# The order of VectorE's and ScalarE's work ahead of the pair products of an RWKV-7 mixer

### What does this kernel compute?

```python
def rwkv7_group(pb, ...):                     # pb = x @ w_in, columns of the second half
    pb = pb + (token_shift(pb) - pb) * mix
    r, k, v, xw, xa, xg = jnp.split(pb, B_SPLITS, axis=-1)
    w_log = -jax.nn.softplus(-(w0 + jnp.tanh(xw) @ w2)) - 0.5
    a = jax.nn.sigmoid(a0 + xa @ a2)
    g = jax.nn.sigmoid(xg) @ g2
    kk = l2_normalize(k * hp(k_k))
    k = k * (1.0 + (a - 1.0) * hp(k_a))
    y = rwkv7_scan(r, w_log, k, v, kk, a)
    ...                                       # group norm, bonus, gate

def step(state, inp):                         # of rwkv7_scan
    r_t, d_t, k_t, v_t, kk_t, a_t = inp       # d = exp(-exp(w_log))
    sa = jnp.einsum('bhvk,bhk->bhv', state, -kk_t)
    state = state * d_t[:, :, None, :] + sa[..., None] * (kk_t * a_t)[:, :, None, :] + v_t[..., None] * k_t[:, :, None, :]
    return state, jnp.einsum('bhvk,bhk->bhv', state, r_t)

# attention half: o = rms_norm(attention, norm_g) * (1 - lam_init)
```

### What was edited?

The two roots change places: on VectorE the attention's squares are summed ahead of the reading of kk's norm, and on ScalarE the attention's root comes ahead of kk's. On VectorE the attention product, the kk product, KR (its r half first, waiting for one decay, then its kk half) and betaT come ahead of the five operations that make N[4], the scaled k. The product with decay N[1] (betaT) waits for the third decay right before it. On ScalarE the copies of the attention's outputs come ahead of the copies of g and of v. The step numbers of `vector_step` and of the roots follow the new order.

```diff
--- before.py
+++ after.py
@@ -257,7 +257,7 @@
         moe_no = {st: n for n, st in enumerate(s for s in stages if s[0] == "E")}
 
 
-        roots = {"M0": ["kk", "attention", "group_norm0", "group_norm1"], "M1": ["qk0", "qk1", "qk2", "qk3", "gdn0", "gdn1", "gdn2", "gdn3"]}
+        roots = {"M0": ["attention", "kk", "group_norm0", "group_norm1"], "M1": ["qk0", "qk1", "qk2", "qk3", "gdn0", "gdn1", "gdn2", "gdn3"]}
         ROOT = {name: n + 1 for n, name in enumerate(x for st in stages for x in roots.get(st, []) + (["ln_M0", "ln_M0b"] if st == "M0" else ["ln_M1", "ln_M1b"] if st == "M1" else ["ln_" + st]))}
         LN_IN = {st: 16 * sum(4 if x[0] == "M" else 2 for x in stages[:i + 1]) for i, st in enumerate(stages)}
 
@@ -415,7 +415,7 @@
 
         STEP = {name: n + 1 for names in (
             ("lam_exp", "tanh_ready", "xg_ready", "g_copied", "v_copied", "bv_ready", "bonus_ready", "xk_ready"),
-            ("lam_sums", "kk_squared", "cum_ready", "k_ready", "kr_ready", "beta_ready", "factors_ready", "lam_rows"),
+            ("lam_sums", "kk_squared", "cum_ready", "kr_ready", "beta_ready", "k_ready", "factors_ready", "lam_rows"),
             ("rk_half", "rk_ready", "value_gated", "bias_gated", "gain_gated", "bonus_v", "bonus_out"),
             ("kk_norm", "g_done", "bv_done", "bonus_done", "xg2_done", "xk_done")) for n, name in enumerate(names)}
 
@@ -943,26 +943,26 @@
                     A_(N[2 * r][:, t, :], ps[:, 4 + 2 * r + t // 2, (t % 2) * SEQ:(t % 2 + 1) * SEQ], ACT.Sigmoid,
                        bias=cols[:, 14 + 4 * r + t:15 + 4 * r + t]).then_inc(S["decay_exp"], 1)
             table(LOG_EXP)
+            inv_root(act, arms, "attention")
             inv_root(act, kk_norm, "kk")
-            inv_root(act, arms, "attention")
 
             act.wait_ge(S["vector_step"], STEP["cum_ready"])
             A_(N[5], N[1], ACT.Exp, scale=-EM).then_inc(S["decays"], 1)
             A_(N[0], N[0], ACT.Exp, scale=-EM).then_inc(S["decays"], 1)
             act.wait_ge(S["decays"], 1)
             A_(N[1], N[1], ACT.Exp, scale=EM).then_inc(S["decays"], 1)
-            act.wait_ge(S["tensor_step"], STEP["g_done"])
-            nc.scalar.copy(g_tm, ps[:, 0:2, :].rearrange("p b (u v) -> p (b u) v", v=CS)).then_inc(S["scalar_step"], 1)
-
-            def rows_out(q, bank):
-                act.wait_ge(S["factors_turned"], 2 * q + 2)
-                return nc.scalar.copy(tm4[:, (0, 3, 1, 2)[q]], ps[:, bank:bank + 2, :].rearrange("p b (c t v) -> p (b c) t v", c=2, t=4))
-
-            rows_out(0, 2).then_inc(S["scalar_step"], 1)
             for tt in range(TT):
                 act.wait_ge(S["outs_turned"], tt + 1)
                 nc.scalar.mul(xT[:, 0:4, tt * P:(tt + 1) * P], ps[:, 4 + tt, :].rearrange("p (k t) -> p k t", k=4), ang[:, 0:1]
                               ).then_inc(S["outsT_ready"], 1)
+            act.wait_ge(S["tensor_step"], STEP["g_done"])
+            nc.scalar.copy(g_tm, ps[:, 0:2, :].rearrange("p b (u v) -> p (b u) v", v=CS)).then_inc(S["scalar_step"], 1)
+
+            def rows_out(q, bank):
+                act.wait_ge(S["factors_turned"], 2 * q + 2)
+                return nc.scalar.copy(tm4[:, (0, 3, 1, 2)[q]], ps[:, bank:bank + 2, :].rearrange("p b (c t v) -> p (b c) t v", c=2, t=4))
+
+            rows_out(0, 2).then_inc(S["scalar_step"], 1)
             for q in (1, 2, 3):
                 rows_out(q, 6 if q == 2 else 4).then_inc(S["tm_out"], 1)
             act.wait_ge(S["tensor_step"], STEP["bv_done"])
@@ -1093,8 +1093,6 @@
             mix_unit(11)
             mix_unit(12)
             attended_out(0)
-            dve.wait_ge(S["tensor_step"], STEP["kk_norm"])
-            ts_(kk_norm, ps[:, 2:4, :].rearrange("p b (t c) -> p (b t) c", t=2), 1e-6, None, ALU.add).then_inc(S["square_ready"], 1)
             o = y_tok[:, :, 0:512]
             sq = y_tok[:, :, 512:1024]
             o4 = o.rearrange("p t (h c) -> p t h c", h=4)
@@ -1102,6 +1100,8 @@
             link(tt_(sq, o, o, ALU.mult))
             link(v.tensor_reduce(arms, sq.rearrange("p t (h c) -> p t h c", h=4), AX, ALU.add))
             ts_(arms, arms, 1.0 / P, 1e-5, ALU.mult, ALU.add).then_inc(S["square_ready"], 1)
+            dve.wait_ge(S["tensor_step"], STEP["kk_norm"])
+            ts_(kk_norm, ps[:, 2:4, :].rearrange("p b (t c) -> p (b t) c", t=2), 1e-6, None, ALU.add).then_inc(S["square_ready"], 1)
             dve.wait_ge(S["mixed_units"], 7)
 
             dve.wait_ge(S["decay_exp"], 4)
@@ -1109,22 +1109,24 @@
                 last = v.tensor_tensor_scan(N[1][:, t, :], chunk_start, N[0][:, t, :], 0.0, ALU.mult, ALU.add)
             link(last)
             tt_(N[0], N[1], N[0], ALU.subtract).then_inc(S["vector_step"], 1)
+            dve.wait_ge(S["root_ready"], 2 * ROOT["attention"])
+            tt_(o4, o4, spread(arms, 3, [P, TT, 4, P]), ALU.mult).then_inc(S["attn_ready"], 1)
+            dve.wait_ge(S["root_ready"], 2 * ROOT["kk"])
+            link(tt_(kk_, kk_, kk_norm, ALU.mult))
+            dve.wait_ge(S["decays"], 1)
+            tt_(KR[:, :, 1, :], N[5], rT, ALU.mult)
+            dve.wait_ge(S["decays"], 2)
+            tt_(KR[:, :, 0, :], N[0], kk_, ALU.mult).then_inc(S["vector_step"], 1)
+            dve.wait_ge(S["vector_step"], STEP["kr_ready"])
             dve.wait_ge(S["decay_exp"], 8)
+            link(tt_(kk_, kk_, N[2], ALU.mult))
+            dve.wait_ge(S["decays"], 3)
+            tt_(betaT, kk_, N[1], ALU.mult).then_inc(S["vector_step"], 1)
 
             for t in range(4):
                 link(ts_(N[4][:, t, :], N[2][:, t, :], 1.0, cols[:, 26 + t:27 + t], ALU.subtract, ALU.mult))
             stt(out=N[4], in0=N[4], scalar=1.0, in1=kT, op0=ALU.add, op1=ALU.mult).then_inc(S["vector_step"], 1)
-            dve.wait_ge(S["root_ready"], 2 * ROOT["attention"])
-            tt_(o4, o4, spread(arms, 3, [P, TT, 4, P]), ALU.mult).then_inc(S["attn_ready"], 1)
-            link(tt_(kk_, kk_, kk_norm, ALU.mult))
-            dve.wait_ge(S["decays"], 2)
-            tt_(KR[:, :, 0, :], N[0], kk_, ALU.mult)
-            tt_(KR[:, :, 1, :], N[5], rT, ALU.mult).then_inc(S["vector_step"], 1)
-            dve.wait_ge(S["vector_step"], STEP["kr_ready"])
-            dve.wait_ge(S["decays"], 3)
-            link(tt_(kk_, kk_, N[2], ALU.mult))
-            tt_(betaT, kk_, N[1], ALU.mult).then_inc(S["vector_step"], 1)
-            dve.wait_ge(S["vector_step"], STEP["beta_ready"])
+            dve.wait_ge(S["vector_step"], STEP["k_ready"])
             link(v.tensor_copy(lamC, N[5][:, :, 63::64]))
             tt_(gammaT, N[4], N[1], ALU.mult).then_inc(S["vector_step"], 1)
             tt_(lam_rows, spread(spread(cm(C_IDC, CS), 1, [P, 4, CS]), 1, [P, NC, 4, CS]), spread(lamC.rearrange("p t c -> p c t"), 3, [P, NC, 4, CS]),
```

More of the change, by code:

```diff
@@ L953, in m0_act @@
             A_(N[1], N[1], ACT.Exp, scale=EM).then_inc(S["decays"], 1)
+            for tt in range(TT):
+                act.wait_ge(S["outs_turned"], tt + 1)
+                nc.scalar.mul(xT[:, 0:4, tt * P:(tt + 1) * P], ps[:, 4 + tt, :].rearrange("p (k t) -> p k t", k=4), ang[:, 0:1]
+                              ).then_inc(S["outsT_ready"], 1)
             act.wait_ge(S["tensor_step"], STEP["g_done"])
@@ L961, in m0_act @@
             rows_out(0, 2).then_inc(S["scalar_step"], 1)
[L962 to L965, removed]
             for q in (1, 2, 3):
```

### What does the profiler show before the change?

How to read it: one execution, slowest core, us unless ns; L and a number is a source line. 1 busy time by engine, 2 the same in 40 slices (tenths; PEclk the granted TensorE clock), 3 DMA queues, 4 the chain that set the end, 5 groups by cost and what they waited for, 6 DMA issues and landing times.

```text
span 1613.8 us, 29983 instructions
## 1 busy us (share of the span) xinstructions
PE 1531.7 (95%) x12372; PEld 969.5 (60%) x12372; DVE 704.7 (44%) x1099; ACT 391.0 (24%) x609; POOL 100.8 (6%) x101
## 2 busy tenths in 40 slices
PE   7889999999999999996999999899999999999995
PEld 7879755544544544545999989666454454454452
DVE  3796544322322322325778555766222222232224
ACT  4352121111111111113677332432111111111111
POOL 1007100000000000002000153100000000000000
PEclk9999999999999999997999999999999999999998
DMA  9310087999999999994443003337999999999992
GB/s 346 131 50 3 11 312 264 418 416 415 419 418 417 419 417 417 419 414 174 157 155 105 1 2 120 126 118 308 409 417 419 417 417 419 417 417 419 418 416 112
DMA packets 103802, 470.83 MB, mean 292 GB/s; under 512 B 10224, under 2 KB 13440, under 8 KB 70448
## 3 DMA queue, kind: packets, MB, share of 16 engines
q1 hardware_dynamic: 101520, 463.28, 71.6%
q0 software_dynamic: 2208, 6.47, 1.2%
HBM read 468.66 MB, written 1.05 MB: 291 GB/s over the span
## 4 chain that ended last, share of the span: by engine, by line
PE 87%; DVE 8%; ACT 3%; issue 1%; DMA 0%; POOL 0%; SPq 0%; DVEq 0%; ACTq 0%
PE ps L2106 28%; PE ps L2126 14%; PE ps L344 11%; PE ps L2151 8%; PE ps L2077 8%; PE ps L537 3%; PE ps L807 2%; PE ps L2118 2%; PE ps L1510 1%; PE ps L527 1%; PE ps L784 1%; PE ps L2245 1%; PE ps L2089 1%; PE ps L1526 1%; ACT w_parts L320 1%
## 5 line engine op out<-in xcount | busy, mean ns | idle before, releaser
L2106 PE MATMUL ps<-wide_ring,arena 128*64 128x512 f32 x2048 | 453.6, 595 | 0.0
L2106 PEld LDWEIGHTS ps<-wide_ring,arena 128*64 128x64 f32 x2048 | 141.4, 137 | 265.1 <-issue 261.2
L2126 PE MATMUL ps<-narrow_ring,arena 128*64 128x512 f32 x1024 | 232.2, 595 | 1.0 <-DVE arena L2464 1.0
L344 PE MATMUL ps<-xT_high,w_parts 128*128 128x256 f32 x1120 | 212.2, 290 | 8.4 <-DVE w_parts L325 3.0
L344 PEld LDWEIGHTS ps<-xT_high,w_parts 128*128 128x128 f32 x1120 | 179.8, 196 | 10.7 <-issue 3.5
L2305 ACT ACTIVATE arena<-ps 128x256 f32<-128x256 f32 x64 | 24.6, 385 | 563.7 <-PE ps L2106 563.7
L2469 DVE TENSOR_TENSOR y_parts<-ps,y_parts 128x512 fp32r<-128x512 f32 x128 | 88.2, 689 | 155.5 <-ACT y_parts L2309 155.5
L2126 PEld LDWEIGHTS ps<-narrow_ring,arena 128*64 128x64 f32 x1024 | 70.7, 137 | 133.4 <-issue 127.9
L2077 PE MATMUL ps<-one_hots,h_parts 128*128 128x256 f32 x1024 | 140.3, 285 | 0.0
L2077 PEld LDWEIGHTS ps<-one_hots,h_parts 128*128 128x128 f32 x1024 | 133.0, 191 | 5.6 <-issue 1.0
L2151 PE MATMUL ps<-y_parts,one_hots_turned 128*128 128x512 f32 x512 | 131.3, 399 | 0.0
(11 more groups left out here) (367 smaller groups left out, 1576.7 us busy)
## 6 DMA issues: line engine op xcount, KB each, us to landing
wide_ring<-in_l_exp_gate SPq DMA_DIRECT2D x128, 1024.0 KB, 9.8
wide_ring<-in_l_exp_up SPq DMA_DIRECT2D x256, 512.0 KB, 11.1
narrow_ring<-in_l_exp_down SPq DMA_DIRECT2D x128, 1024.0 KB, 17.1
wide_ring<-in_l_w_in SPq DMA_DIRECT2D x18, 1024.0 KB, 9.3
wide_ring<-in_l_w_in SPq DMA_DIRECT2D x36, 512.0 KB, 7.4
wide_ring<-in_l_w_out SPq DMA_DIRECT2D x12, 512.0 KB, 5.1
wide_ring<-in_l_w_out SPq DMA_DIRECT2D x6, 1024.0 KB, 7.6
ln_gain<-in_l_ln_g POOLq DMA_DIRECT2D x4, 512.0 KB, 6.2
```

The source lines that it names most:

```text
L344: last = nc.tensor.matmul(ps[:, u % 4, half * 256:(half + 1) * 256], lhsT, rhs, start=(n == 0), stop=(n == 3 * KT - 1))
L2106: last = mm(ps[64 * e:64 * e + 64, 4 + p, :], hTe[:, p, kt, 64 * e:64 * e + 64], gu_view((wide0 + 2 * p + e) % RING, kt), start=(kt == 0), ...
L2126: last = mm(ps[64 * e:64 * e + 64, 6 + h, :], turned[:, p, j * P + 64 * e:j * P + 64 * e + 64], narrow[:, slot, j * D + h * 512:j * D + h ...
```

### How fast was the old version?

| | before |
|---|---|
| time, median of 3 runs | 1616.14 us (1614.85 to 1617.19) |
| the profiled execution | 1615.63 us, span 1613.8 us |
| TensorE busy | 1531.7 us (95%) |
| VectorE busy | 704.7 us (44%) |
| ScalarE busy | 391.0 us (24%) |
| granted TensorE clock, mean | 0.978 |

### Faster or slower?

New time over old: 0.9977, so close to no change.

| | before | after |
|---|---|---|
| time, median of 13 runs | 1616.16 us (1610.79 to 1617.4) | 1612.3 us (1608.42 to 1614.63) |
| ratio | | 0.9977, 95% interval [0.9968, 0.9986] |
| the profiled execution | 1615.63 us, span 1613.8 | 1613.97 us, span 1612.1 |
| granted TensorE clock, mean | 0.978 | 0.98 |

The changed kernel is faster by 3.9 us by the medians and by 3.7 us by the ratio (0.0023 of 1616.2), with an interval from 2.3 to 5.2 us.

What follows compares the result with a forecast made beforehand. The prediction took VectorE to bound the kernel at this point, with TensorE waiting for betaT. Its sum was 1616.1 - 2.2 = 1613.9 us, range 1611.9 to 1615.8.

Steps and rivals of the forecast that it cites:

- VectorE bounds the stretch, and 2.74 us move off it less 0.5 us of waiting: Ahead of the pairs: N[4]'s 2.74 us goes behind betaT, less about 0.5 of root waiting, so kk product starts 2.3 us earlier.
- The roots must change places: On ScalarE: the same two roots in the other order, both done by 115.09 us; attention product fits 113.73 to 114.95.
- The evictions have slack, and TensorE leads from there: Behind the pairs: VectorE's eighth eviction ends near 133.0 us, TensorE wants it only at 134.6; expert loads follow TensorE.
- Nearly all of 2.3 us arrives, as 2.2 us: Whole kernel: nearly all of the 2.3 us gained ahead of the pairs reaches the end, counted as 2.2 us.
- Slower through the clock: TensorE's holes shift the clock; remaining pairs and solve's start run at 1.2 GHz, costing some 5 us, ending near 1619 us.
- The gain if the clock stayed up, about 3.8 us: In the pairs: if TensorE's clock stayed at the upper level, evictions would cap the gain at about 3.8 us, 1612.3 us.

### Why was the prediction right, and where its sum was too small?

**The cause.** The kernel got faster because the scaled k (N[4]), 2.74 us of VectorE's time, no longer stands ahead of betaT, whose end starts the pair products (the pairs, L823), and because the attention's root comes ahead of kk's, so that VectorE doesn't wait for it instead. Of the pairs only the second half needs N[4], through gammaT. GpSimd reads it too (L474), which the prediction left out, but at 135.4 us of the changed kernel's trace, behind the pairs. The pairs start 2.25 us earlier: 15.15 us behind the first lora product (L762, the last event on the path that the change can't touch) instead of 17.40, and 15.17 against 17.39 in a second pair of traces. With N[4] put back ahead and all else of the change kept, they started at 17.40 again and the ratio to before was 0.9994 [0.9979, 1.001], against 0.9977 [0.9968, 0.9986] for the whole change. The two intervals just overlap; it is the start of the pairs that tells the kernels apart.

**VectorE bounds the stretch, and 2.74 us move off it less 0.5 us of waiting.** Right in kind and nearly in size: forecast 2.3 us, measured 2.25. Between the attention product and the kk product VectorE waits 0.36 us for the larger root.

**The roots must change places.** This held: the sum relied on the attention product fitting ahead of the other root. With N[4] moved and all else in the old order, VectorE waited 1.56 us for the attention's root, and the pairs started 16.36 us behind the first lora product, so 1.0 of the 2.2 us comes with the move and 1.2 with the rest of the new order. The roots account for the 1.2: VectorE's waits are 1.56 us there and 0.36 with the whole change. The order of KR's halves and of ScalarE's copies was not tried by itself. That is at the start of the pairs; by time the move alone was as good as the whole (ratio 0.9978 [0.9963, 0.9992]), since its pairs had 2.9 us of the lower clock and not 4.1, which gave back half of the 1.2 us, and the rest is below what the runs resolve.

**The evictions have slack, and TensorE leads from there.** Right. VectorE copies each pair's result out of PSUM (an eviction). In the trace of the changed kernel the eighth ended at 134.18, and the solve's first product started at 136.4 us, 2.2 us later (forecast 1.6).

**Nearly all of 2.3 us arrives, as 2.2 us.** All of it did, but as the size of the whole gain this term was too small. At the first product of the experts, the next stage, the two pairs of traces differ by 3.2 us on the mean (2.5 to 3.9), and by time the gain was 3.7 us (2.3 to 5.2). A second comparison of the same two kernels gave 3.1 us (ratio 0.9981 [0.9968, 0.9995], 0.8 to 5.2 us), so 2.2 us is not ruled out by the times together. The prediction let the whole effect of the clock stay as it was, at 4.9 us of 1.2 GHz in the pairs. Measured were 4.9 and 4.3 us in the two traces of before and 4.1 and 4.0 with the change: 0.26 us in the length of the pairs on the mean. Another 0.68 us came behind the pairs. A gap of issue at one product is 0.54 us shorter there, 0.73 us with the old order of roots and copies and 0.19 with the new, in three traces each, with no cause found. Whether the 0.68 us belongs to the change is not shown: the kernel with N[4] moved alone has the long gap and took 125.7 us behind its pairs, the changed kernel 126.1 and 125.6. The Trainium skill ("TensorE: Matmul & The Clock Gate", Part 1: The HAM clock gate) says that the moment at which the clock changes is not tied to the kernel's start and so differs from run to run. The traces agree: two executions of the same kernel had 4.9 and 4.3 us of low clock in the same pairs.

**Slower through the clock.** It did not happen. The new hole in TensorE's work, 1.8 us ahead of the turn of v, left the clock at 1.00, and the transposes behind it ran in 1.09 us instead of 1.97. The idle time of 5.4 us ahead of the pairs did bring the clock down, as the 5.4 us ahead of the transposes had before, but it rose again within the pairs and was 1.00 in the rest of them and up to 170 us.

**The gain if the clock stayed up, about 3.8 us.** Nearly right in size, wrong in what sets it. With 6 matmuls of constants, their results never read, in the hole between the transposes and the pairs, the clock stayed at 1.00, the pairs ended 22.98 us behind the first lora product instead of 24.3, and the triangular solve behind them began 3.8 us earlier than in the kernel before on the mean (26.7 against 30.4 and 30.7). TensorE was held by gammaT for 0.40 us and by its own turns, not by evictions: the eighth ended at 132.8 and the solve began at 133.7 us. Only 0.4 to 1.1 us more than with the change was left of that at the first expert product. Both kernels have two low stretches of 3.4 us farther on, so these don't explain what was lost, and its cause stays open. The ratio to before was 0.9969 [0.9953, 0.9984], whose interval overlaps that of the change.

**Range and chances.** 1612.3 us lies in the range of 1611.9 to 1615.8, near its low end. Within 0.2% was called the likeliest, with 0.76; the ratio says 0.23% faster, which is the outcome that had been given 0.20, though its interval of 0.14% to 0.32% holds both sides of that line. The gain was 3.9 us by the medians where 2.2 us was forecast, and the runs explain only a part of the rest, so that the time still fell into the range owes something to the range's width.

### What carries over to other kernels?

Where one engine's queue bounds a stretch, ask of each operation ahead of the one that releases the bottleneck engine who reads its result: what only the later half reads goes behind the release, and the requests to the other engines are ordered as their answers will be needed. An operation moved away uncovers the next wait, so subtract that wait (here 0.36 us, and 1.56 us where the roots kept their order). Behind idle time the start alone doesn't say when the matmuls end: here 2.9 to 4.9 us of the pairs ran at the lower clock, and two orders whose starts differ by 1.2 us ended 0.6 us apart.

### What did the runs show of the hardware that was not expected?

- Holes of TensorE on the same path differ in effect: 1.8 us left the clock at 1.00, the ones of 4.4 and 5.4 us brought it to 0.50. The pairs that started at 0.50 took 8.6 to 9.6 us instead of 7.1 at full clock.
- Filling the 5.4 us hole with six fp32 matmuls of 128x512 (5.3 us) kept the clock up at no delay of the pairs. The same filling made twice as long delayed them by 4.0 us, and its kernel still reached the next stage no later (149.31 us against 149.44): its clock stayed at 1.00 also at two places some 50 and 70 us later, where the other traces have low stretches, and behind the pairs it took 3.4 us less (123.0 against 126.5). Why it stayed there was not found.
- Executions differ by about as much as this change is worth, or more, in parts that it doesn't touch: the first lora product starts at 106.30 and 107.33 us in the two traces of before and between 106.64 and 108.51 in those of the other kernels, and the profiled execution of the changed kernel took 1353.1 us from the first expert product to its end in one trace (1612.1 - 259.00) and 1349.1 in the other (1607.2 - 258.08). A change of 2 to 3 us is read from the local distance between two events, not from the spans.
